# A mixture-of-experts layer on one core: the embedding's result kept in DRAM, its SBUF areas lent to half of a weight unit

**Profiler page.** How to read it: one execution, slowest core, us unless ns; L and a number is a source line. 1 busy time by engine, 2 the same in 40 slices (tenths; PEclk the granted TensorE clock), 3 DMA queues, 4 the chain that set the end, 5 groups by cost and what they waited for, 6 DMA issues and landing times.

```text
span 586.6 us, 6390 instructions
## 1 busy us (share of the span) xinstructions
PE 439.4 (75%) x2689; PEld 215.0 (37%) x2689; DVE 85.5 (15%) x243; ACT 74.7 (13%) x199; POOL 22.7 (4%) x43
## 2 busy tenths in 40 slices
PE   9999999998946865486448744875485686489992
PEld 8886544542412331133112311241124142145551
DVE  2005340630200110011001100100013020011116
ACT  4001142620101000000000000000000010021125
POOL 0108001000000000000000000000000000000000
PEclk9999999999977876888687878877886897599997
DMA  8998959779999999999999999999999999999931
GB/s 317 407 311 337 411 226 357 283 291 412 428 429 425 428 428 429 427 426 427 429 428 429 429 428 428 429 428 428 429 427 427 420 429 427 369 362 361 360 121 72
DMA packets 43225, 223.75 MB, mean 381 GB/s; under 512 B 4432, under 2 KB 21504, under 8 KB 32576
## 3 DMA queue, kind: packets, MB, share of 16 engines
q1 hardware_dynamic: 41472, 217.80, 91.4%
q0 software_dynamic: 1568, 5.52, 2.6%
q10 hardware_dynamic: 160, 0.07, 0.0%
HBM read 222.32 MB, written 1.06 MB: 381 GB/s over the span
## 4 chain that ended last, share of the span: by engine, by line
PE 51%; DMA 41%; DVE 2%; SPq 2%; issue 2%; ACT 2%; DVEq 0%; ACTq 0%
DMA ring<-in_w_up 19%; DMA ring<-in_w_down 13%; PE psum L1303 11%; DMA ring<-in_w_gate 9%; PE psum L1063 7%; PE psum L1283 5%; PE psum L1118 4%; PE psum L1477 4%; PE psum L1425 3%; PE psum L1444 3%; PE psum L1067 2%; PE psum L1256 2%; PE psum L1042 1%; PE psum L1211 1%; PE psum L1456 1%
## 5 line engine op out<-in xcount | busy, mean ns | idle before, releaser
L1303 PE MATMUL psum<-ring,bias_area 128*32 128x512 f32 x896 | 128.3, 729 | 94.2 <-DMA ring<-in_w_down 40.2
L1303 PEld LDWEIGHTS psum<-ring,bias_area 128*32 128x32 f32 x896 | 33.6, 129 | 169.8 <-issue 168.8
L1425 PE MATMUL psum<-ring,bias_area 128*32 128x512 f32 x256 | 35.9, 723 | 19.1 <-DMA ring<-in_w_up 15.2
L1063 PE MATMUL psum<-hT,ring 128*128 128x256 f32 x192 | 42.1, 380 | 0.0
L1256 PE MATMUL psum<-pool_area,h_sb 128*128 128x128 f32 x256 | 35.9, 299 | 7.5 <-issue 6.8
L1256 PEld LDWEIGHTS psum<-pool_area,h_sb 128*128 128x128 f32 x256 | 34.0, 212 | 19.9 <-issue 18.2
L1063 PEld LDWEIGHTS psum<-hT,ring 128*128 128x128 f32 x192 | 36.3, 190 | 5.4 <-issue 0.4
L1477 PE MATMUL psum<-ring,bias_area 128*128 128x512 f32 (+1 forms) x80 | 30.6, 519 | 2.2 <-ACT bias_area L576 2.2
L1118 PE MATMUL psum<-ring,hT 128*128 128x512 f32 x64 | 29.5, 599 | 0.0
L1383 PE MATMUL psum<-qk_area,pool_area 128*128 128x512 f32 x48 | 22.0, 602 | 5.4 <-DVE qk_area L930 5.4
L1425 PEld LDWEIGHTS psum<-ring,bias_area 128*32 128x32 f32 x256 | 9.7, 130 | 42.5 <-issue 42.5
(11 more groups left out here) (197 smaller groups left out, 333.4 us busy)
## 6 DMA issues: line engine op xcount, KB each, us to landing
ring<-in_w_down SPq DMA_DIRECT2D x32, 2048.0 KB, 16.8
ring<-in_w_gate SPq DMA_DIRECT2D x31, 2048.0 KB, 18.7
ring<-in_w_up SPq DMA_DIRECT2D x30, 2048.0 KB, 19.3
ring<-in_w_in SPq DMA_DIRECT2D x3, 2048.0 KB, 18.4
ring<-in_w_out SPq DMA_DIRECT2D x2, 2048.0 KB, 10.1
ring<-in_w_ple_gate SPq DMA_DIRECT2D x4, 1024.0 KB, 14.4
x_sb<-in_x SPq DMA_DIRECT2D x2, 512.0 KB, 4.3
ring<-in_w_in SPq DMA_DIRECT2D x1, 1024.0 KB, 9.0
```

Source lines behind the costliest of these rows:

```text
L1063: return pe.matmul(psum[:, chunk_bank[m], half:half + SEQ], w[c // 2][:, c % 2, P * m:P * m + P], hT[:, c, :], start=(c == 0 and m % 2 == ...
L1303: last = pe.matmul(psum[SLOTS * e:SLOTS * e + SLOTS, bank, :], lhsT[:, SLOTS * e:SLOTS * e + SLOTS], slots[e][:, lo:lo + 512], start=start ...
L1425: last = pe.matmul(psum[SLOTS * e:SLOTS * e + SLOTS, bank, :], xT[:, c, SLOTS * e:SLOTS * e + SLOTS], experts[e][:, 512 * c:512 * c + 512] ...
```

**Timings so far.**

| | before |
|---|---|
| median of 3 runs | 587.07 us (586.91 to 588.9) |
| the profiled execution | 588.77 us, span 586.6 us |
| moved by DMA | 223.75 MB, mean 381 GB/s |
| PE busy | 439.4 us (75%) |
| DVE, ACT, POOL busy | 85.5, 74.7, 22.7 us |
| the chain that ended last | PE 51%, DMA 41% |

**Reference program.**

```python
def reference(x, p, ...):            # SEQ 256, D_MODEL 1024, all float32
    h = rms_norm(x, g_mix)
    q, k, v, u = split(h @ w_in)                         # 1024 x 2048
    x = x + concat(attention(q, k, v), pooling_mixer(u)) @ w_out
    x = x + hier_moe(rms_norm(x, g_ffn))                 # top-1 of 4 groups, then top-2 of its 8 experts
    gate = sigmoid(rms_norm(x, g_ple) @ w_ple_gate)
    x = x + (p @ w_ple_proj) * gate                      # the embedding: 256 x 256 @ 256 x 1024
    return rms_norm(x, g_final)

def hier_moe(h, ...):                # 32 experts in all, D_EXPERT 512
    for every expert e:
        y += gate_e * ((silu(h @ w_gate[e]) * (h @ w_up[e])) @ w_down[e])
```

**Modification.** The down weights of a quad come in four units (parts); unit 11 is the last down unit of the first quad. Its first two experts (0.5 MB each) are now loaded into the two areas that held the embedding's tiles, as soon as each tile has been written to a DRAM buffer, and only its other two experts go through the ring. The tile writes, the waits for them to land and the two early loads stand on the SyncE queue between the other early parts and the ring's loads. The embedding is read back into the same two areas on the SyncE queue behind the last weights, and VectorE waits for this. The short matmuls that keep TensorE busy (`stay_warm`) take the identity as operand instead of a piece of `hT`.

```diff
--- before.py
+++ after.py
@@ -56,6 +56,7 @@
 
 
 EARLY = (4, 2, 6)
+HALF_EARLY, HALF = 11, 2
 FIRST_EXPERT_UNIT = W_IN_UNITS + W_OUT_UNITS - len(EARLY)
 STEP_UNITS = QUADS_PER_STEP * QUAD_UNITS
 STEP_USES = STEP_UNITS // RING
@@ -158,6 +159,7 @@
         bias_row = v_area[0:HEADS, SEQ:SEQ + BIAS_ROW]
         v_sb = v_area[:, :].rearrange("p (t n) -> p t n", t=TILES)
         ple = [v_area[:, :], hT[:, 0:4, :].rearrange("p c t -> p (c t)")]
+        half_early_place = ple
         bias_of = bias_area[:, :].rearrange("p (h k) -> p h k", h=HEADS)
         xT = bias_area[:, 0:1024].rearrange("p (c s) -> p c s", c=8)
         hidden = bias_area[:, 1024:1536]
@@ -196,6 +198,7 @@
 
         psum = ctx.enter_context(nc.psum_tensor("psum", [P, 8, 512], F32))
 
+        ple_dram = nc.dram_tensor("embedding_kept", [TILES, P, D], F32, kind="Internal").ap()
         bias_dram = nc.dram_tensor("bias_by_distance", [HEADS, BIAS_ROW], F32, kind="Internal").ap()
 
 
@@ -223,6 +226,8 @@
         probs_scaled, attn_ps, attnT_sb, mix_ps = map(sem, ("probs_scaled", "attn_ps", "attnT_sb", "mix_ps"))
         logitsT_ps, logitsT_sb, logits_ps, exp_in, exp_out, chosen, rank_ps, routed = map(
             sem, ("logitsT_ps", "logitsT_sb", "logits_ps", "exp_in", "exp_out", "chosen", "rank_ps", "routed"))
+        ple_out_done = [sem(f"ple_out_done{t}") for t in range(TILES)]
+        ple_back, fourth_early_in = sem("ple_back"), sem("fourth_early_in")
         pT_ps, pT_sb, ple_ps, ple_sb = map(sem, ("pT_ps", "pT_sb", "ple_ps", "ple_sb"))
         open_ps, opened, final_x, gained, final_out, final_out_act = map(
             sem, ("gate_logits_ps", "gate_opened", "final_x", "gained", "final_out", "final_out_act"))
@@ -284,6 +289,16 @@
                 n = 1024 // len(places)
                 for i, place in enumerate(places):
                     queue.dma_start(place, (w_gate, w_up)[kind][0, part][:, e, n * i:n * i + n]).then_inc(arrived, 16)
+
+        def keep_ple(queue, t):
+
+            queue.wait_ge(ple_sb, 2 * t + 2)
+            queue.dma_start(ple_dram[t], ple[t]).then_inc(ple_out_done[t], 16)
+
+        def load_half_early(queue, e):
+
+            queue.wait_ge(ple_out_done[e], 16)
+            queue.dma_start(half_early_place[e], w_down[0, HALF_EARLY % 4][:, e, :]).then_inc(fourth_early_in, 16)
 
         def broadcast(row):
             return row.rearrange("(o n) -> o n", o=1).broadcast_to([P, row.shape[0]])
@@ -359,7 +374,10 @@
                     position = ring_position(u, stage == "first")
 
                     sp.wait_ge(free, step * STEP_UNITS + position - base + 1)
-                    if comes_by_part(stage, q, kind):
+                    if stage == "first" and u == HALF_EARLY:
+                        sp.dma_start(expert_unit(position % RING)[:, HALF:, :], w_down[quad0 + q, part][:, HALF:, :]
+                                     ).then_inc(arrived[position % RING], 16)
+                    elif comes_by_part(stage, q, kind):
                         w = (w_gate, w_up, w_down)[kind]
                         sp.dma_start(expert_unit(position % RING), w[quad0 + q, part]
                                      ).then_inc(arrived[position % RING], 16)
@@ -378,8 +396,12 @@
             load_early(sp, 1, (0,), second_early_in)
             sp.wait_ge(logitsT_ps, 1)
             load_early(sp, 1, (2,), second_early_in)
+            keep_ple(sp, 0)
             sp.wait_ge(ple_ps, 2 * TILES)
             load_early(sp, 1, (1, 3), second_early_in)
+            load_half_early(sp, 0)
+            keep_ple(sp, 1)
+            load_half_early(sp, 1)
             load_step(0, 0, slot_in, ring_free, 0, in_ring[RING:], "first")
             sp.wait_ge(routed, 1)
             fullest = sp.value_load(most_int[0:1, 0:1], min_val=0, max_val=SEQ)
@@ -405,6 +427,8 @@
                 else:
                     sp.dma_start(unit(slot), (whole_gate if kind == "gate" else whole_up)[quad, part]
                                  ).then_inc(slot_in[slot], 16)
+            for t in range(TILES):
+                sp.dma_start(ple[t], ple_dram[t]).then_inc(ple_back, 16)
             for t in range(TILES):
                 for half in range(2):
 
@@ -990,7 +1014,7 @@
             dve.wait_ge(rooted, 6)
             dve.reciprocal(rstd[:, 4:6], root[:, 4:6]).then_inc(inverted, 2)
             dve.wait_ge(gain_ready, 1)
-            dve.wait_ge(ple_sb, 2 * TILES)
+            dve.wait_ge(ple_back, 16 * TILES)
             for n, (t, lo, hi, _) in enumerate(PIECES):
                 gate, x_part = h_sb[:, t, lo:hi], x_sb[:, t, lo:hi]
                 dve.wait_ge(opened, n + 1)
@@ -1036,14 +1060,14 @@
                     if c % 4 == 3:
                         last.then_inc(turned_ps, 1)
 
-            def stay_warm(bank, n, what=filler):
+            def stay_warm(bank, n, what=ident):
 
                 for _ in range(n):
                     last = pe.matmul(psum[:, bank, 0:P], what, what, start=True, stop=True)
                 return last
 
             pe.wait_ge(filler_ready, 1)
-            stay_warm(7, 10)
+            stay_warm(7, 10, filler)
             pe.wait_ge(ident_in, 16)
             pe.wait_ge(gains_in, 16)
             pe.transpose(psum[:, 4, 0:8], gain_rows, ident[0:8, 0:8]).then_inc(gains_ps, 1)
@@ -1274,6 +1298,10 @@
                     position = ring_position(u, first_quad)
                     pe.wait_ge(arrived[position % RING],
                                step * (16 * STEP_USES) + 16 * ((position - base) // RING + 1))
+                    if first_quad and u == HALF_EARLY:
+                        pe.wait_ge(fourth_early_in, 16 * HALF)
+                        return [[(half_early_place[e] if e < HALF else expert_unit(position % RING)[:, e, :]
+                                  )[:, lo:lo + 512] for lo in (0, 512)] for e in range(QUAD)]
                     return [[expert_unit(position % RING)[:, e, lo:lo + 512] for lo in (0, 512)]
                             for e in range(QUAD)]
 

```

**Forecast.** The prediction took the single SyncE queue's saturated transfers as the bound. The ring's remaining half unit would end near 130.3 us against 129.1, and the read back cost nothing: 587.1 + 1.2 = 588.3 us, range 586.2 to 590.4.

**Effect.** Slower: a run takes 0.54% more time than it did.

| | before | after |
|---|---|---|
| median | 587.91 us (586.91 to 588.9, 7 runs) | 590.91 us (589.98 to 591.85, 7 runs) |
| ratio | | 1.0054, 95% interval 1.0043 to 1.0065 |
| the profiled execution | 588.77 us, span 586.6 us | 591.85 us, span 589.6 us |
| moved by DMA | 223.75 MB | 225.85 MB |

The change costs 3.0 us by the medians. Measured beside the changed kernel, the kernel before was at 587.91 us, 0.8 us above the three runs known ahead; of the miss of 2.6 us on the time, that much is the base, and the rest is the shift, 3.0 us where 1.2 us was forecast.

The account below looks back on a forecast made before the run.

Parts of the forecast that it names:

- What sets the end: SyncE queue's transfers, saturated at 427 GB/s from 200 to 500 us, set the end; delays ahead come through undiminished.
- The read back costs nothing: Behind the last gate weights, issued by 555.5 us: 1.05 MB, 2.5 us, before the product at 572.84 us, so no cost.
- The sum: Around 118 to 130 us: second write lands near 125, remaining half unit ends near 130.3 against 129.1, stream 1.2 us later.
- The gap as room for a gain: At 122 to 124 us, DMA share 0.30: 1.4 us of idle transfers that the early load and writes could use.
- Without any wait the same bytes would win about 0.3 us: Same bytes moved with no queue wait for writes: about 0.3 us gained, 586.8 us.
- The strongest other side: SyncE queue's wait for the second write lasts 3 us longer, if writes go slower among reads: 591.3 us; no separate chance.

**Why the prediction was wrong.**

The main cause: the embedding's 1.05 MB, written out just ahead of a saturated stream of transfers. With the embedding written out and read back, and nothing loaded early, so that no queue stood still ahead of the stream, the kernel took 590.00 us against 587.88 us, 2.1 of the 3.0 us. The rest is the queue's wait for the writes to land: with all the waits and 4 KB writes it took 588.73 us, 0.85 us more than before. By the medians the two add up to the 3.0 us; by the ratios they are 2.4 and 1.35 us against 3.2 us, within the intervals. That the written bytes make most of the loss is shown from both sides. How they cost it is shown in part only, as said at the end of this section.

- **What sets the end: right.** It was said that the SyncE queue's transfers set the end up to 506 us and that any delay ahead comes through undiminished. The chain's first wait on the stream ended 3.2 us later, at 194.42 for 191.20 us, its last 3.3 us later, and the time rose by 3.0 us. Not every delay of such a wait comes through, though: with the first tile's write alone, and both traces counted from the load of w_down that went out near 105 us, the first wait ended 1.0 us later and the execution no later.
- **The read back costs nothing: right.** It landed at 569.7 us, and the product that needs it started at 575.94 us.
- **The sum: the second write's landing mis-sized by 2 us, and with it the wait's end.** The sum had the ring's remaining half unit wait for the second write to land, near 125, against an issue at 122.82 us before, with 0.5 MB less to move behind it, and so 1.2 us. The write landed near 127.0 us and the next issue was at 127.05. With that the same sum gives 127.05 - 122.82 = 4.2 us, less 1.2 us, which is 3.0 us, the measured shift; but a sum that charges the writes only through the wait is not the whole mechanism, as the point after next shows. The error of 2 us was made at the first write: it was to be over near 119.4 us, but issued at 114.57 it took 7.1 us and landed at 121.7. Before, the early weights that went out at 110.96 us took 8.6 us, until 119.6, and the write stands behind them. So the second write went out at 122.08 instead of 120 us, and the queue waited 4.5 us for it. Without the bytes the same issue comes near 125.0 us (at 123.95 us with 4 KB writes, in a run that was 1.04 us ahead at this point), and the sum gives 1.0 us where 0.85 was measured: it is the written bytes that make up the other 2 us. The DMA share before falls to 0.28 from 118 to 120 us, which invites an end near 119.4 us; but a low mean share is not the landing of the last part.
- **The gap as room for a gain: wrong.** The prediction named 1.4 us of idle transfers at 122 to 124 us as what the early half could use. With the half unit loaded early and no write at all the time was 587.83 us, nothing gained: the gap moved to 128 to 130 us (share 0.82 for 1.03), since the next load of the ring went out at 127.77 us, when TensorE had given its slot back. That load could not go out sooner, so what was moved sooner ahead of it only left the transfers idle behind it.
- **"Without any wait the same bytes would win about 0.3 us": wrong.** With the writes and early halves on GpSimd's queue, where SyncE waits for none of them, the kernel took 590.27 us, 2.4 us slower than before. This is the step that hid the main cause: it put the cost of the written bytes themselves at nothing. Two gaps, of 118 to 120 and 122 to 124 us, were idle for 2.8 us, and 2.8 less the 2.5 us of the writes is its 0.3 us. The two writes don't fare alike. The first tile's alone gave 587.31 us, no loss: it moves in the first gap, ahead of the last early weights. The second's alone gave 589.26 us, 1.3 us slower: it is issued only at 118.84 us and moves between these weights and the ring's unit. It did find the second gap (352 GB/s in it for 111 before), and was not free: behind it 309 GB/s were moved for 420. The ring's unit landed 7.3 us after its issue before and 9.4 us after it behind the second write, while the next load still went out 5 us after it.
- **The strongest other side: near in number, not in cause.** It was a wait for the second write 3 us longer than the sum had, if writes go slower among reads, 591.3 us. The wait was not longer, 4.5 us against the sum's 5, from 120 to 125 us; it ended 2 us later since it began later. And the wait is not the main cost: without it, with the writes on GpSimd's queue, 2.4 us of loss were left.

The wait for a write is paid even for few bytes: 4 KB were waited for 4.6 us behind 1.5 MB of weights. Whether the writes and weights in another order would shorten it was not tried.

What stays open is how the bytes cost their time. With both writes and no early half the weights were only 0.38 MB behind by 155 us, 0.9 us at 428 GB/s, where the traced execution was 1.7 us late and the medians 2.1 us apart. Why less is moved behind the second write than before, at nearly the same DMA share, no run shows; nor whether 1.05 MB read in that place would cost the same as 1.05 MB written. It is open too why the two writes together cost 2.1 us, when the second alone costs 1.3 and the first alone nothing. The intervals overlap (1.0026 to 1.0053 for both, 1.0016 to 1.0035 for the second). The first may use up room that the second would have found; that is argued, not shown.

**What to carry to other kernels.**

Before you count idle time of the transfers as room for an earlier load, look at what releases the load behind it: here a slot given back at 127.8 us, so that filling the gap gained nothing. Spilling a tile to make place for an early load adds its bytes to what the transfers move; the first tile's were free in time that was idle anyhow, the second's, right ahead of the saturated stream, cost 1.3 us, about the time of their bytes, though they too found idle time. And a queue that waits for its own transfer waits for all that stands in front of it: take the landing of the transfers ahead from their issue and time to landing, not from the place where the mean DMA share falls.

**What the hardware showed that was not expected.**

A full DMA share is no measure of progress. From 120 to 122 us the trace with both writes and no early half had this row, in which 0.94 of the engines' time moved 244 GB/s, where the kernel before had 0.99 and 363 GB/s:

```profile
120.00:122.00 2.00, 2.00 (x21) 0.84 (x14) 1.69 (x11) 0.00 (x0) 0.00 (x0) 1.00 0.94 244
```

This needs no write: with the half unit loaded early and nothing written, 0.97 of the time from 122 to 124 us moved 277 GB/s.

The 16 parts of a 2 MB unit also land apart, and the unit counts from its last. In the saturated stream before, the last landed 1.9 us after the first, with little change from unit to unit; with both writes and no early half 3.6 us, with the writes on GpSimd's queue 4.0 us, with the whole change 2.0 us. In the trace with both writes the middle part of the unit that came near 191 us was 1.0 us later than before and the last 2.2 us. The Trainium skill, in "DMA: Bandwidth & Descriptors", section "Why a DMA increments its semaphore by 16 and not by 1", says that the engines of one transfer finish independently and the semaphore counts them; the trace agrees, by these spreads. Each comes from a single trace. The second tile's write alone, 1.3 us slower, had 3.6 us. But the early half without writes had 2.6 us and the first tile's write alone 2.9 us, both at no cost in time, and the whole change, the slowest, 2.0 us, so the spread is not shown to be a cause.
